# A retimed first stage: x tiles asked for ahead of outputs, one weight group and the key gathers later, the u products at other positions

## The chip, the cores and the metric

The kernel runs on 8 cores of one Trainium2 chip as one program, each core with its own prompt sequence and four decode samples. The metric is the device time of the slowest core, in microseconds.

## The reference, cut to what matters

The reference is one inference step of a decoder layer. The change touches only its first part: the norm, the combined projection with its rotary part, and the first scores of the decode samples against their paged keys.

```python
hn = rmsnorm(x, lw['norm_mix'])
proj = hn @ lw['w_in']                       # columns: q | k | v | u, 512 each
q = proj[..., :D_ATT]; k = proj[..., D_ATT:2*D_ATT]; v = proj[..., 2*D_ATT:3*D_ATT]
u = proj[..., 3 * D_ATT:]                    # input of the S5 state-space half
q = rope_partial(q, pos); k = rope_partial(k, pos)
# decode samples: s = q . k over 8192 cached keys per sample, read through a page table
# outputs, among others: k and v of every prompt row and sample
```

## The kernel before, in words

The program has stages with a barrier between them (`stage_end`: every engine waits for every other). The first, `entry_stage`, is the one that changes. It handles 17 tiles of rows in a fixed order that is written out by hand for each engine: position 0 is the tile of the 4 decode samples, positions 1 to 16 are prompt tiles of 128 rows. Position p means: the x tile is loaded into one of three buffers (`sp_x`, SyncE's queue); ScalarE sums its squares (`act_square`); GpSimd makes the inverse root (`pool_root`); VectorE scales it into bf16 `xb` (`dve_xb`); TensorE transposes it into `ptr` (`pe_turn_x`); ScalarE copies that to `hnB` (`act_hn`); TensorE multiplies by weight groups 0 and 1 (q and k, into `pqk`) and 2 (v, into `pvu`) in `pe_qkv`; ScalarE copies to `qkf` and `vf`; VectorE rotates q and k in `qkf` in place (`dve_rope`); ScalarE casts to `qkb`; TensorE transposes q and k into `ptq`; ScalarE copies that to `qkT`. k and v go out to memory from `qkf` and `vf` (SyncE's queue), which have two buffers each, so position p waits until the outputs of position p-2 have left.

Three other jobs ride along.

- The u product: `pe_u(b)` multiplies weight group 3 by four tiles at once, four groups of 8 matmuls into the two `pvu` buffers that v uses too, each copied out by ScalarE into `uTd`. `pe_u_samples` does it for the samples.
- The state-space powers: `dve_sum(k)`, three VectorE operations for each of eight powers, and `act_spread(k)`, two ScalarE copies each into `bT`.
- The first 16 key tiles of the first sample: `pool_gather_k` asks for 1 MB of cache rows by an indirect DMA on GpSimd's queue into one of two `kt_early` buffers; `dve_key` multiplies by the query `qb_early` in place (L139) and reduces (L140). A buffer is asked for again only after its reduction.

Which position carries which of these is set by small tables: `KEYS_AT[p]` lists key tiles, `POWERS_AT` and `SPREAD_AT` powers. The engines run their lists strictly in order and meet through semaphores. The four weight groups (`winb`, cast from f32 to bf16 on the way) come through GpSimd's queue; x, outputs, constants and `qb_early` (8 KB written out and read back as 128 copies of a row) through SyncE's.

## Time and profile before

| what | value |
|---|---|
| time, median of 3 runs | 1193.8 us (1193.29 to 1199.45) |
| the profiled execution's own time | 1201.75 us |
| its span, slowest core (core 0) | 1200.2 us |
| spans of the eight cores | 1177.0 to 1200.2 us |
| PE, DVE, ACT, POOL busy, share of the span | 81%, 68%, 48%, 33% |
| first stage on core 0, from the start to the first instruction behind its barrier | 189.7 us |

The span runs from a core's first to its last instruction; 1.55 us of the profiled execution lie around it. That execution was 8 us above the median of the timed runs, so differences are carried over from it, not its level. The busy shares are averages over all stages; the first stage is some 16% of the span.

### The profile page before, as it was taken

The page shows a single profiled execution, that of the slowest core. Times are in us where ns is not written, and L with a number is a line of the kernel's source. Part 1 is how long each engine was busy: PE and PEld are TensorE (multiplying, and loading weights), DVE is VectorE, ACT ScalarE, POOL GpSimd, SP SyncE. Part 2 cuts the span into 40 slices and gives each one's busy share as a digit, 9 for nine tenths or more (in the row PEclk, how much of TensorE's full clock was granted, in tenths as well). Part 3 has the DMA queues.
Part 4 walks back from the last instruction along what each step waited for, and adds up shares of the span by engine and source line. Part 5 has one row for each costly group of instructions (what it writes and reads, how often), then busy time and mean ns, then how long its engine had stood idle before and what let it go on. Part 6 is the DMA issues. An engine that isn't in the chain of part 4 may idle for free.

```text
span 1200.2 us, 18345 instructions; the slowest of 8 cores (1177.0 to 1200.2 us)
## 1 busy us (share of the span) xinstructions
PE 973.5 (81%) x6248; PEld 506.7 (42%) x6248; DVE 819.0 (68%) x1181; ACT 578.9 (48%) x1057; POOL 401.3 (33%) x343
## 2 busy tenths in 40 slices
PE   2789895465466677767788889999999999999997
PEld 1334443233223343444444445545555555444443
DVE  6769898557657878779848769887766666422222
ACT  3766657453235667767873235444443434211111
POOL 4336444356533335335500066991002210000000
PEclk9979897578877878879899989999999999999999
DMA  8857765577389779769835897997228992232221
GB/s 186 201 185 237 259 208 166 94 119 155 88 199 231 204 198 219 202 172 217 232 125 191 226 275 204 206 233 140 36 55 149 162 174 53 82 123 105 105 105 54
DMA packets 61721, 197.38 MB, mean 164 GB/s; under 512 B 9872, under 2 KB 19600, under 8 KB 52928
## 3 DMA queue, kind: packets, MB, share of 16 engines
q0 software_dynamic: 29520, 133.22, 49.4%
q1 hardware_dynamic: 32112, 63.01, 15.7%
q8 instruction: 53, 0.87, 0.3%
q14 instruction: 36, 0.29, 0.1%
HBM read 232.71 MB, written 29.62 MB: 219 GB/s over the span
## 4 chain that ended last, share of the span: by engine, by line
PE 54%; DVE 16%; issue 9%; DMA 9%; ACT 6%; POOL 4%; another core or an unknown queue 1%; SPq 1%; ACTq 0%; DVEq 0%; POOLq 0%
PE opx L1963 13%; PE opx L1870 8%; PE opx L1875 6%; PE optr L1875 5%; PE fpa L1870 4%; PE opx L1728 3%; DVE s_kt L139 3%; PE psO L1359 2%; DMA wup<-w_up 2%; PE pqk L312 2%; DVE l_sc L140 2%; ACT eE L1407 2%; DMA winb<-w_in 2%; DMA kt_early<-cache_k,s_idx 2%; PE psS L1341 1%
## 5 line engine op out<-in xcount | busy, mean ns | idle before, releaser
L1963 PE MATMUL opx<-wdb,mT 128*128 128x512 bf16 (+1 forms) x748 | 161.7, 379 | 1.7 <-DVE cbuf L1919 1.7
L1407 ACT ACTIVATE eE<-psS 128x1024 bf16<-128x1024 f32 (+3 forms) x160 | 141.2, 895 | 43.1 <-PE psS L1347 18.3
L1359 PE MATMUL psO<-vA,eE 128*128 128x129 bf16 x1088 | 106.0, 246 | 56.4 <-ACT eE L1407 49.8
L1359 PEld LDWEIGHTS psO<-vA,eE 128*128 128x128 bf16 x1088 | 78.3, 110 | 92.5 <-issue 91.1
L1870 PE MATMUL opx<-hn2T,wup 128*128 128x412 bf16 (+1 forms) x584 | 113.9, 337 | 3.1 <-DMA wup<-w_up 3.1
L1963 PEld LDWEIGHTS opx<-wdb,mT 128*128 128x128 bf16 (+1 forms) x748 | 72.5, 97 | 90.8 <-issue 2.5
L1889 ACT ACTIVATE cbuf<-opx,f_cvb,f_cvw 128x410 f32<-128x410 f32 (+1 forms) x73 | 50.6, 693 | 119.5 <-PE opx L1870 114.9
L1875 PE MATMUL opx<-hn2T,wup 128*128 128x410 bf16 (+1 forms) x448 | 86.9, 336 | 0.0
L1970 ACT ACTIVATE djunk<-dxt 128x1024 bf16<-128x1024 f32 (+1 forms) x17 | 18.0, 1057 | 137.7 <-DVE dxt L1978 137.7
L1875 PE MATMUL optr<-hn2T,wup 128*128 128x410 bf16 (+1 forms) x432 | 83.8, 336 | 0.0
L1978 DVE TENSOR_TENSOR dxt<-dxt,opx 128x1024 f32<-128x1024 f32 (+1 forms) x17 | 20.7, 1221 | 91.6 <-PE opx L1963 91.6
L114 POOL DMA_INDIRECT s_kt<-cache_k,s_idx x34 | 50.6, 1487 | 83.9 <-DVE l_sc L140 76.8
L1870 PEld LDWEIGHTS opx<-hn2T,wup 128*128 128x128 bf16 x584 | 55.3, 97 | 49.9 <-issue 6.8
L1812 POOL DMA_DIRECT2D wup<-w_up x38 | 20.9, 560 | 158.5 <-PE optr L1875 105.1
L140 DVE TENSOR_REDUCE l_sc<-s_kt 128x32 f32<-128x2048 f32 x32 | 73.1, 2286 | 1.1
L139 DVE TENSOR_TENSOR s_kt<-s_kt,s_qbc 128x2048 f32<-128x2048 f32 x32 | 73.1, 2284 | 0.2 <-DVE l_sself L1241 0.2
L1915 DVE SCALAR_TENSOR_TENSOR cbuf<-opx,f_cvw,cbuf 128x410 f32<-128x410 f32 (+1 forms) x73 | 46.8, 641 | 37.0 <-ACT cbuf L1889 36.4
L1341 PE MATMUL psS<-qkT 64*128 64x512 bf16 (+3 forms) x320 | 65.4, 404 | 6.7 <-ACT eE L1407 3.8
L1532 POOL TENSOR_TENSOR l_kt<-l_kt,l_qbc 128x2048 f32<-128x2048 f32 x14 | 63.8, 4565 | 0.6 <-PE optr L1875 0.4
L1894 ACT ACTIVATE cbuf<-cbuf 128x410 f32<-128x410 f32 (+1 forms) x110 | 59.1, 537 | 3.0 <-DVE cbuf L1919 2.1
L1728 PE MATMUL opx<-wob,mixT 128*128 128x512 bf16 x256 | 60.5, 392 | 0.0
L1870 PE MATMUL fpa<-hn2T,wup 128*128 128x412 bf16 (+1 forms) x296 | 58.7, 341 | 1.0 <-DVE cbuf L1919 0.8
(332 smaller groups left out, 1905.5 us busy)
## 6 DMA issues: line engine op xcount, KB each, us to landing
wup<-w_up POOLq DMA_DIRECT2D x38, 512.0 KB
xt<-xp SPq DMA_DIRECT2D x16, 512.0 KB
oxt<-xp SPq DMA_DIRECT2D x16, 512.0 KB, 6.1
xscr<-oxt SPq DMA_DIRECT2D x16, 512.0 KB, 8.1
dxt<-xscr SPq DMA_DIRECT2D x16, 512.0 KB, 3.3
o_yp<-dxt SPq DMA_DIRECT2D x16, 512.0 KB, 2.8
wdb<-w_down POOLq DMA_DIRECT2D x22, 256.0 KB, 11.0
winb<-w_in POOLq DMA_DIRECT2D x4, 1024.0 KB, 12.8
```

The source lines that it names most:

```text
L114: g.pool.indirect_dma_start(out=bufs[T % n][:].rearrange("p a b -> p (a b)"), out_offset=None, in_=g.cache_k, in_offset=bass.IndirectOffse ...
L139: g.dve.tensor_tensor(out=kt[:], in0=kt[:], in1=qb[:].unsqueeze(1).to_broadcast([128, 4, 512]), op=ALU.mult)._wait_ge(g.k_kt[T % 4], 16 * ...
L140: g.dve.reduce_sum(out=g.sc[:, jj * 4:(jj + 1) * 4, :], in_=kt[:].rearrange("p t (a d) -> p t a d", d=64), axis=AX.X)._wait_ge(g.k_prod, T ...
L1341: a = pe.matmul(b_[:, c, qlo:512], lhsT=kT[64 * c:64 * c + 64, h, kb * 128:(kb + 1) * 128], rhs=qT[64 * c:64 * c + 64, h, QB * 512 + qlo:Q ...
L1359: a = pe.matmul(accO(i), lhsT=eE[m % 2][:, c, qt * 128:(qt + 1) * 128], rhs=vA[:, kb, h, :], start=first, stop=(kb == 4 * QB + qt), skip_g ...
L1407: act.activation(out=eE[m % 2][:, :, qlo:512], in_=bank["qk", m, 0][:, :, qlo:512], func=AF.Exp, scale=0.125)._wait_ge(s_qk, 2 * m + 2).th ...
L1532: pool.tensor_tensor(out=kt[:], in0=kt[:], in1=late.qbc[:].unsqueeze(1).to_broadcast([128, 4, 512]), op=ALU.mult)._wait_ge(g.k_kt[T % 4], ...
L1728: m = pe.matmul(px[i % 2][:n, hf, :], lhsT=mixT[:, kc, c0:c0 + n], rhs=wob[:, kc, hf * 512:(hf + 1) * 512], start=(kc == 0), stop=(kc == 7))
L1870: m = pe.matmul(pa[x % 3][:, :nb + 2], lhsT=wup[0][WBUF[sn]][:, kc, k * 128:(k + 1) * 128], rhs=hn2T[:, kc, c0:c0 + nb + 2], start=(kc == ...
L1875: m = pe.matmul(pg[x % 4][:, :nb], lhsT=wup[1][WBUF[sn]][:, kc, k * 128:(k + 1) * 128], rhs=hn2T[:, kc, 2 + c0:2 + c0 + nb], start=(kc == ...
L1894: act.activation(out=cbuf[(x - 1) % 4][:, :n1], in_=cbuf[(x - 1) % 4][:, :n1], func=AF.Silu)._wait_ge(s_tap, x).then_inc(s_sl, 1)
L1963: m = pe.matmul(px[i % 2][:n, hf, :], lhsT=mT[:, fc, c0:c0 + n], rhs=wdb[:, fc, hf * 512:(hf + 1) * 512], start=(fc == 0), stop=(fc == NFC ...
```

## The change

SyncE: x tiles 3 and 4 are asked for at once (without waiting for weight group 2), x(p+5) ahead of the outputs of position p where x(p+4) was before, and `qb_early` is loaded in position 1, behind that position's outputs. GpSimd: weight group 0 is asked for first of all, and only group 1 waits for the norm weights `gmx`; one memset of `bT` goes behind the first two roots; group 3 and the causal mask `negm` are asked for in position 1, the first two key gathers in position 2. ScalarE: the columns' exponentials and sines come ahead of the first squares, `hn(3)` ahead of `square(4)`, and the spreads are thinned over positions 2 to 6. VectorE: one power each in positions 2 to 5; key tiles 0 and 1 at positions 4 and 5, 2 and 3 at 6, 5 and 6 at 9. The u products stand at positions 6, 9, 12, 16 where they were at 4, 8, 12, 16, those of the samples at 6.

```diff
-KEYS_AT = [[]] * 4 + [[0, 1], [2], [3], [4], [5, 6], [7], [8], [9], [10, 11], [12], [13], [14], [15]]
-POWERS_AT = {2: (4, 5), 3: (6, 7)}
-SPREAD_AT = {3: (4, 5), 4: (6, 7)}
+KEYS_AT = [[]] * 4 + [[0], [1], [2, 3], [4], [5], [6, 7], [8], [9], [10, 11], [12], [13], [14], [15]]
+POWERS_AT = {2: (4,), 3: (5,), 4: (6,), 5: (7,)}
+SPREAD_AT = {2: (2,), 3: (3,), 4: (4, 5), 5: (6,), 6: (7,)}
+U_AT = {6: 0, 9: 1, 12: 2, 16: 3}
...
@@ sp_all
-            sp_x(3)
-            sp.wait_ge(s_w[2], 16)
-            sp_x(4)
+            sp_x(3), sp_x(4)
             for p, (c0, n) in enumerate(ORDER_IN):
-                if 1 <= p and p + 4 < 17:
-                    sp_x(p + 4)
+                if p + 5 < 17:
+                    sp_x(p + 5)
                 sp.wait_ge(s_vu, USE["v", p] + 1)
...
                 if p == 0:
-                    sp_first_query(g, s_ks)
+                    sp.wait_ge(s_ks, 1)
+                    sp.dma_start(out=g.qscr, in_=g.qsf[:, :]).then_inc(g.k_qscr, 16)
+                elif p == 1:
+                    sp.wait_ge(g.k_qscr, 16)
+                    sp.dma_start(out=g.qb_early[:], in_=AP(g.qscr.tensor, 0, [[0, 128], [1, 512]])).then_inc(g.k_qb, 16)
@@ pool_all
             g.own_pool.up(pool.memset(half[:], -0.5))
+            pool_w(0)
             pool.memset(bT[0:64, :, :, :, 16:32], 0.0)._wait_ge(g.own_pool.h, g.own_pool.n).then_inc(s_bz, 1)
             pool.wait_ge(s_gmx, 16)
-            pool_w(0), pool_w(1)
-            pool.memset(bT[64:128, :, :, :, 0:16], 0.0).then_inc(s_bz, 1)
-            pool.wait_ge(s_bz, 2)
+            pool_w(1)
+            pool.wait_ge(s_bz, 1)
             pool_root(0), pool_root(1)
-            pool.memset(g.vA[:, :, :, 128:129], 1.0)
+            pool.memset(bT[64:128, :, :, :, 0:16], 0.0)._wait_ge(s_r, 2).then_inc(s_bz, 1)
+            pool.memset(g.vA[:, :, :, 128:129], 1.0)._wait_ge(s_bz, 2)
...
             pool.wait_ge(s_w[1], 16)
-            pool_w(3)
-            pool.dma_start(out=g.negm[:], in_=g.trimask).then_inc(g.s_tri, 16)
             pool_root(3)
...
                 if p == 1:
-                    pool.wait_ge(s_w[3], 16)
+                    pool_w(3)
+                    pool.dma_start(out=g.negm[:], in_=g.trimask).then_inc(g.s_tri, 16)
+                if p == 2:
                     pool_gather_k(g, 0, g.kt_early), pool_gather_k(g, 1, g.kt_early)
@@ pe_all
-                if p == 4:
+                if p == 6:
                     pe_u_samples()
-                if p % 4 == 0:
-                    pe_u(p // 4 - 1)
+                if p in U_AT:
+                    pe_u(U_AT[p])
@@ act_all
             g.act_columns(0)
+            g.act_columns(1)
             act_square(0), act_square(1)
-            g.act_columns(1)
...
+            act_hn(3)
             act_square(4)
-            act_spread(2), act_spread(3)
             for p in range(2, 17):
-                if p < 16:
+                if 2 < p < 16:
                     act_hn(p + 1)
```

Three places in the order of the built programs. First ScalarE where position 2 begins; `hnB<-ptr` is `act_hn(3)`, `junk,rr<-xt` is `act_square`, `bT<-tmp` a spread, the first row is `qkb` of position 1. Before:

```order
L412 ACTIVATE qkb<-qkf 128x1024
L373 ACTIVATE junk,rr<-xt 128x1024
L392 ACTIVATE bT<-tmp_60 64x2x16x16 x2
L392 ACTIVATE bT<-tmp_61 64x2x16x16 x2
L378 ACTIVATE hnB<-ptr 128x8x128
L401 ACTIVATE qkf<-pqk 128x1024
```

The same place on ScalarE with the change:

```order
L408 ACTIVATE qkb<-qkf 128x1024
L374 ACTIVATE hnB<-ptr 128x8x128
L369 ACTIVATE junk,rr<-xt 128x1024
L397 ACTIVATE qkf<-pqk 128x1024
L404 ACTIVATE vf<-pvu 128x512
L378 ACTIVATE qkT<-ptq 128x8x128
L369 ACTIVATE junk,rr<-xt 128x1024
L408 ACTIVATE qkb<-qkf 128x1024
L388 ACTIVATE bT<-tmp_60 64x2x16x16 x2
```

The two spreads that stood ahead of `qkf` of position 2 now stand behind it, one at the end of position 2 and one in position 3. Second GpSimd's queue from position 1 on; `vA<-vf` is the copy of v, the two `rr` rows a root. Before:

```order
L272 CAST vA<-vf 128x4x128
L246 TENSOR_SCALAR rr<-rr 128x1
L247 TENSOR_TENSOR rr<-rr,e_half 128x1
L114 DMA kt_early_65<-cache_k,s_idx 128x2048
L114 DMA kt_early_66<-cache_k,s_idx 128x2048
L272 CAST vA<-vf 128x4x128
```

The same place on GpSimd with the change:

```order
L266 CAST vA<-vf 128x4x128
L241 TENSOR_SCALAR rr<-rr 128x1
L242 TENSOR_TENSOR rr<-rr,e_half 128x1
L245 DMA winb<-w_in 128x4096
L276 DMA negm<-trimask 128x128
L266 CAST vA<-vf 128x4x128
L241 TENSOR_SCALAR rr<-rr 128x1
L242 TENSOR_TENSOR rr<-rr,e_half 128x1
L106 DMA kt_early_65<-cache_k,s_idx 128x2048
L106 DMA kt_early_66<-cache_k,s_idx 128x2048
```

Weight group 3 and the mask now stand ahead of the first gathers on this queue, and the gathers one position later. Third TensorE at position 4, from the transposition of x (`ptr`) on. Before:

```order
L293 MATMUL ptr<-idb,xb 128x128 x8
L312 MATMUL pqk<-winb,hnB 128x512 x16
L318 MATMUL pvu<-winb,hnB 128x512 x8
L302 MATMUL ptq<-idb,qkb 128x128 x8
L334 MATMUL pvu<-hnS,winb 128x4 x32
L326 MATMUL pvu<-hnB,winb 128x512 x32
L293 MATMUL ptr<-idb,xb 128x128 x8
```

The same place on TensorE with the change:

```order
L289 MATMUL ptr<-idb,xb 128x128 x8
L308 MATMUL pqk<-winb,hnB 128x512 x16
L314 MATMUL pvu<-winb,hnB 128x512 x8
L298 MATMUL ptq<-idb,qkb 128x128 x8
L289 MATMUL ptr<-idb,xb 128x128 x8
L308 MATMUL pqk<-winb,hnB 128x512 x16
L314 MATMUL pvu<-winb,hnB 128x512 x8
```

The u products of the samples (x32, 4 columns) and of the first block (x32, 512 columns) have left position 4; they come two positions later.

## Rows read from the trace of the kernel before

**Rows 1.** Spans and mean granted clock by core, 3 of 8.

```profile
core 0: 1200.2 us, clock 0.909
...
core 2: 1199.4 us, clock 0.906
core 3: 1197.0 us, clock 0.911
```

**Rows 2.** Who waited for whom, core 0, 0 to 190: total, times, longest.

```profile
DVE rtmp L474 <- ACT qkf L401: 14.5, 5, 7.8
...
ACT junk L373 <- DMA xt<-xp: 10.6, 4, 3.8
```

**Rows 3.** Timeline of ScalarE, core 0: start, us, instruction, idle before.

```profile
40.37 1.06 ACT L412 ACTIVATE qkb<-qkf 128x1024 bf16<-128x1024 f32 x1
...
43.46 2.57 ACT L392 ACTIVATE bT<-tmp 64x512 bf16<-64x512 f32 x4
...
46.97 1.02 ACT L401 ACTIVATE qkf<-pqk 128x1024 f32<-128x1024 f32 x1
...
66.39 1.02 ACT L401 ACTIVATE qkf<-pqk 128x1024 f32<-128x1024 f32 x1
...
91.24 1.00 ACT L378 ACTIVATE hnB<-ptr 128x1024 bf16<-128x1024 bf16 x1
...
97.16 1.02 ACT L378 ACTIVATE hnB<-ptr 128x1024 bf16<-128x1024 bf16 x1
```

**Rows 4.** Timeline of VectorE, core 0.

```profile
49.66 0.68 DVE L487 TENSOR_TENSOR tm<-raw_bcq,fbr 128x512 f32<-128x512 f32 x1
...
87.17 0.42 DVE L474 TENSOR_TENSOR rtmp<-qkf,rope 128x256 f32<-128x256 f32 x1 [7.78 <-ACT qkf L401]
...
88.37 2.28 DVE L139 TENSOR_TENSOR kt_early<-kt_early,qb_early 128x2048 f32<-128x2048 f32 x1
...
92.89 1.27 DVE L461 SCALAR_TENSOR_TENSOR xb<-xt,rr,gmx 128x1024 bf16<-128x1024 f32 x1
...
100.49 1.27 DVE L461 SCALAR_TENSOR_TENSOR xb<-xt,rr,gmx 128x1024 bf16<-128x1024 f32 x1
...
108.13 1.27 DVE L461 SCALAR_TENSOR_TENSOR xb<-xt,rr,gmx 128x1024 bf16<-128x1024 f32 x1
...
120.67 1.27 DVE L461 SCALAR_TENSOR_TENSOR xb<-xt,rr,gmx 128x1024 bf16<-128x1024 f32 x1
...
126.33 2.29 DVE L139 TENSOR_TENSOR kt_early<-kt_early,qb_early 128x2048 f32<-128x2048 f32 x1 [3.19 <-DMA kt_early<-cache_k,s_idx]
```

**Rows 5.** Timeline of GpSimd, core 0.

```profile
189.70 2.66 POOL L731 MEMSET wC<- 128x3072 bf16 x1 [7.84 <-ACTq L74]
```

**Rows 6.** Timeline of TensorE, core 0.

```profile
34.82 1.89 PE L348 MATMUL pvu<-winb,hnS 128*4 128x512 bf16 x8 [1.90 <-DMA winb<-w_in]
...
88.39 3.62 PE L312 MATMUL pqk<-winb,hnB 128*128 128x512 bf16 x16
```

**Rows 7.** DMA issues, core 0, 0 to 220: KB each, median us to landing.

```profile
winb<-w_in POOLq DMA_DIRECT2D x4, 1024.0 KB, 12.8
...
qb_early<-qscr SPq DMA_DIRECT2D x1, 256.0 KB, 6.5
```

**Rows 8.** Windows of the first 10 us, core 0: engines, clock, DMA share, GB/s.

```profile
0.00:5.00 5.00, 0.00 (x0) 0.00 (x0) 2.12 (x2) 1.50 (x2) 4.04 (x10) 1.00 0.18 56
5.00:10.00 5.00, 0.00 (x0) 0.00 (x0) 2.02 (x14) 1.15 (x2) 1.14 (x2) 1.00 0.79 214
```

**Rows 9.** Timeline of ScalarE, core 3.

```profile
39.26 1.06 ACT L412 ACTIVATE qkb<-qkf 128x1024 bf16<-128x1024 f32 x1
...
61.23 1.02 ACT L401 ACTIVATE qkf<-pqk 128x1024 f32<-128x1024 f32 x1
```

**Rows 10.** The chain that ended last, core 0, two pieces.

```profile
46.06 14.68 DMA xt<-xp
...
116.63 9.68 DMA kt_early<-cache_k,s_idx
```

More of the change, by code:

```diff
@@ L99, in dve_index @@
     g.dve.tensor_copy(out=f2(g.idx), in_=g.k_pff[:, 0:n])._wait_ge(o.h, o.n).then_inc(g.k_idx, 1)
-def sp_first_query(g, s_ks):
-    g.sp.wait_ge(s_ks, 1)
-    g.sp.dma_start(out=g.qscr, in_=g.qsf[:, :]).then_inc(g.k_qscr, 16)
-    g.sp.wait_ge(g.k_qscr, 16)
-    g.sp.dma_start(out=g.qb_early[:], in_=AP(g.qscr.tensor, 0, [[0, 128], [1, 512]])).then_inc(g.k_qb, 16)
 def pool_gather_k(g, T, bufs):
@@ L202, in entry_stage @@
             USE["v", p] = len(USE)
-            if p == 4:
+            if p == 6:
                 USE["us"] = len(USE)
-            if p and p % 4 == 0:
+            if p in U_AT:
                 for cu in range(4):
-                    USE["u", p // 4 - 1, cu] = len(USE)
+                    USE["u", U_AT[p], cu] = len(USE)
         hn = lambda p: hnB[(p - 1) // 4 % 2][:, :, (p - 1) % 4 * 128:(p - 1) % 4 * 128 + 128] if p else hnS[:]
@@ L361, in pe_all @@
                 pe_turn_qk(p - 1)
-                if p == 4:
+                if p == 6:
                     pe_u_samples()
-                if p % 4 == 0:
-                    pe_u(p // 4 - 1)
+                if p in U_AT:
+                    pe_u(U_AT[p])
             pe_turn_qk(16)
@@ L444, in act_all @@
                     act_spread(k)
-                if p == 4:
+                if p == 6:
                     u = USE["us"]
                     act.activation(out=g.uS[:].rearrange("p a b -> p (a b)"), in_=pvu[u % 2][:, 0:16], func=AF.Copy)._wait_ge(s_pvu, u + 1).then_inc(s_vu, 1)
-                if p % 4 == 0:
-                    b = p // 4 - 1
+                if p in U_AT:
+                    b = U_AT[p]
                     if b == 0:
```

## The prediction, made before the changed kernel ran

> **What bounds the stage now.** The first stage alone changes, and everything behind its barrier starts when it ends: at 189.7 us on core 0 [rows 5]. I read its waits first. VectorE's largest in the stage is for `qkf`, the copy of q and k by ScalarE: 14.5 us in five waits [rows 2]. Behind ScalarE stand late x tiles (10.6 us in four) [rows 2]; the chain follows one of them for 14.68 us from its request at 46.06 [rows 10]. The timelines say how these add up. ScalarE ends `qkb(1)` at 41.4, but starts `qkf(2)` only at 46.97, since `square(4)` waits for its x and two spreads (2.57) lie between [rows 3]; `qkf(4)` starts at 66.39 [rows 3]. On core 3 the same copy starts at 61.23 [rows 9]: no late x there. Then `pe_u(0)` at position 4 holds back position 5, and VectorE stands 7.78 us before `rope(5)` at 87.17 [rows 4]. From then on VectorE is the bound. A position with one key takes 7.64 (100.49 to 108.13), one with two 12.54 (to 120.67) [rows 4], where TensorE's q and k product takes 3.62 of it [rows 6]. The exception is the key behind a double position: a gather needs 9.68 from request to landing [rows 10], and key 7 waits 3.19 for it [rows 4].
>
> So what the change can give lies between 41 and 108 us. Position 8 begins on VectorE at 108.13 [rows 4] with keys 0 to 4 done, before and after the change alike, and from there to position 12 both lists hold one double and three single positions, then the same. What is gained at the start of position 8 is the gain of the stage, unless a wait is added later.
>
> **The start, up to 41 us: nothing, -1 to +1.** Weight group 0 is asked for at about 1.5 us and finds idle DMA engines: their share is 0.18 in the first 5 us and 0.79 in the next [rows 8], 5.2 us of idle time, of which I count those behind 3.7 us, about 1.7, as won. But the engines carry more before group 2 lands: x(4) and x(5), 1 MB at the 214 GB/s of the second window [rows 8], at least 2.5 us at rates like these when shared less well, where before part of group 3 was in the way for about 1.5. The two cancel, and group 2 ends this part: TensorE waits for it until 34.82 [rows 6]. Moving the sines and a memset changes what stands idle anyway. I take 0.
>
> By the Trainium skill (DMA: Bandwidth & Descriptors, "Anatomy of one DMA") a GpSimd transfer costs some 2.0 us plus its bytes by 436 GB/s, so 4.4 us for 1 MB. The row has 12.8 from request to landing of a group [rows 7], so here the sharing decides, not the transfer; by the page's figure the start would gain 3 us more and the mask (below) would never be late.
>
> **Positions 2 to 4.** One ScalarE position lasts at most 5.9 us (`hn` at 91.24 to the next at 97.16, a short wait included) [rows 3]; a spread adds 2.57/2 = 1.3 [rows 3]. After the change `hn(3)` (0.9) and `square(4)` (1.1, x long there) follow `qkb(1)`, so `qkf(2)` starts at 43.4 instead of 46.97. Two positions with one spread each are 2 x 7.2: `qkf(4)` starts at 57.8 instead of 66.39, 8.6 earlier. On core 3 only the spreads and not x were in the way; its `qkb(1)` stands at 39.26 [rows 9] where core 0's is at 40.37 [rows 3], so the same walk gives 57.8 - 1.1 = 56.7 against 61.23: 4.5 earlier.
>
> **Positions 4 to 7, core 0.** VectorE, with xb 1.2, rope 1.2 (87.17 to 88.37), key 4.5 (88.37 to 92.89), power 3 x 0.7 = 2.1 [rows 4]: rope(4) at 58.8, power 6, key 0: 66.6. Position 5 (xb, rope, power 7, key 1) is 9.0: 75.6. Position 6 (xb, rope, two keys) is 11.4: 87.0. There the u product now stands. ScalarE reaches it after qkb(6) at 79.0 and the last spread, 80.5; one of four u groups is done by then, and three remain of 1.8 each (half of the 3.62 for 16 matmuls [rows 6]): 85.9; transposition and q, k product 4.1, copy 1.0: rope(7) can start at 91.0, where VectorE was ready at 88.2. The 7.78 of before has become 2.8. Key 4 is asked for after key 2 (82.5), and lands 9.7 + 0.7 later, 92.9: hardly behind the rope. Position 8 begins at 97.4. Ropes beside GpSimd's copies run longer; I add 0.6: 98.0, against 108.13.
>
> **What the moves cost.** Group 3, the mask and the gathers now go onto GpSimd's queue at about 45, 45.5 and 48, while `qb_early` (6.5 us to land [rows 7]) and outputs use the same engines. (a) The mask lands behind group 3; with the 12.8 of [rows 7] that is 58, and VectorE wants it at 55.5, ahead of xb(6): xb(6) then ends at 59.2 against 57.8 for `qkf(4)`, 0.4 at rope(4). Bounds 0 and 3. (b) k(2) must have left before `qkf(4)` at 57.8; it is behind `qb_early` and x(7) on SyncE's queue, and the chain's 14.68 for an x asked for in such a crowd [rows 10] would make it 62: bounds 0 and 4. (a) and (b) delay the same moment; together I take 1.5, nearer to no stall because x(5) and x(6) are gone from the crowd. (c) Gather 0 stands behind group 3: 48 + 9.7 [rows 10] is 57.7 if nothing is ahead, 57.8 + 9.7 = 67.5 if its data start only when the group has landed; wanted at 62. Bounds 0 and 5.5; group 3 has most of its time behind it by 48, so I take 0. So position 8 begins at 99.5: the stage of core 0 is 8.6 shorter.
>
> Key tiles come under no new limit: with every gather at 9.68 a buffer's cycle is 4.5 + 0.7 + 9.7 = 14.9 for two keys, eight of them from 62 on end at 181, when the stage ends anyhow.
>
> **The sum.** Core 0: 1200.2 - 8.6 = 1191.6. Core 3: 4.5 less the same 1.5 is 3.0: 1197.0 - 3.0 = 1194.0. Core 2 has 1199.4 [rows 1] and I put its gain between, about 6.5: 1192.9. The slowest core is then core 3 and the span falls from 1200.2 to 1194.0, 6.2 us. The profiled execution took 1201.75, 8 above the median of 1193.8; I carry the difference over: 1193.8 - 6.2 = 1187.6. A measurement of this kernel can tell about 0.5%, 6.0 us, from no change.
>
> **Rivals.**
> 1. The crowd eats it. (a), (b) and (c) at their upper bounds don't add, but 4 to 5 us at rope(4) or key 0, where I took 1.5, leave core 0 some 5.5 and core 3 nothing: the slowest core is at 1197, 3 less than 1200.2, and the time 1191. For it: the engines are already nearly full after 46 us, as the 14.68 of x(6) says [rows 10]. Against it: two x tiles less.
> 2. The start moves too. If group 0's early landing pulls group 2 ahead by 3 us, `qkf(2)` follows, and all of the stage: 1184. For it: 5.2 us of idle DMA [rows 8]. Against: VectorE's powers and ropes run without a gap up to there, so at most 1 to 2 would be used.
> 3. No effect: the u product at position 6 with a spread and the samples ahead of it costs as much as at 4, and the stall only moves. Then rope(7) waits 7 instead of 2.8, position 8 begins 4 later and core 3 gains nothing (1197, so 3 less), and if other cores lose some of theirs, 1193. Against: at position 6 VectorE has two keys to cover it.
> 4. Slower: the first gather lands late. It stands behind group 3 on one queue. It decides when it lands after about 71 on core 0 (62 + 8.6) and 65 on core 3. Each us beyond goes into the stage of that core. At 75 on all cores, core 3 loses 9 and ends at 1206, 6 more than 1200.2: 1200. The Trainium skill (same page, "Queues, rings and completion order") has each engine take turns between queues packet by packet, so a gather on GpSimd's queue does not pass group 3, and SyncE's outputs take half of the turns. Against it: the upper bound of (c) is 67.5, which costs core 3 some 2.5 beyond its gain and core 0 nothing.
>
> **Chances.** The forecast (stage shorter by 5 to 10 on core 0, 1184.5 to 1190): 0.42. Rival 1: 0.25. Rival 2: 0.12. Rival 3: 0.11. Rival 4: 0.10. Faster by over 0.5% is rival 2 and most of the forecast's case, with a part of the others: 0.52; within 0.5% 0.37; slower 0.11. The forecast's own range is 1184.5 to 1190. The whole range goes from 1180, under rival 2, to 1195.5, above rivals 1 and 3; rival 4 lies outside.
>
> **What would show it.** Right: no wait of `junk` for x after 40 us; `qkf(2)` at 43 to 44 and `qkf(4)` at 57 to 60 on core 0; rope(7) waiting 2 to 4 for `qkf`; xb(10) at 98 to 101 on all cores, which now lie closer together; barrier at 180 to 182 on core 0. Wrong: a wait of VectorE for the mask over 3, a wait of `qkf` for `o_kp` over 3, a wait of key 0 for its gather, or weight group 2 later than 36.

## The result, and the profile after

The changed kernel takes 1209.24 us (median of 13 runs, 1200.58 to 1291.46), the kernel before beside it 1199.97 (13 runs, 1193.29 to 1306.86). The ratio of the runs in which no die lost clock is 1.0078, 95% interval 1.0048 to 1.0109: slower by some 0.8%, where a gain of 0.5% was forecast. (A part of all executions of either kernel runs with one die at a lower clock and takes longer; ratios and profiles leave these out, medians don't.) The profiled execution took 1201.2 us.

The two profiled executions don't show it: that of before took 1201.75 us, and its slowest core lies at the same span [rows 1] as this one's. Spans and granted clock of the kernel after:

```profile
core 0: 1199.6 us, clock 0.912
...
core 2: 1197.9 us, clock 0.912
core 3: 1195.1 us, clock 0.919
```

What the change touches is the first stage, and there all eight cores agree. GpSimd's timeline of core 0 (start, us, instruction, idle before) at the barrier, 189.70 before [rows 5]:

```profile
195.22 2.66 POOL L727 MEMSET wC<- 128x3072 bf16 x1 [7.83 <-ACTq L74]
```

The same row read on each core gives the table's last column; its means over the eight cores carry less noise than one run's time, and I judge most experiments by them.

| mean of 8 cores, us (lowest to highest) | xb(3) starts | qkf(4) starts | xb(10) starts | stage ends |
|---|---|---|---|---|
| before | 36.4 | 63.3 (60.8 to 66.4) | 104.5 | 185.0 (181.1 to 189.7) |
| after | 40.4 | 70.4 (68.1 to 73.1) | 112.5 | 192.5 (190.0 to 195.7) |

The stage is 7.5 us longer; 7.5 of 1200 is 0.6%, within the interval. From xb(10) to the barrier it is 80.5 before and 80.0 after, so all of the loss arises before xb(10). Who waited for whom on core 0 up to the barrier (total, times, longest), the view of [rows 2]:

```profile
ACT qkf L397 <- DMA o_kp<-qkf: 9.8, 1, 9.8
DVE rtmp L470 <- ACT qkf L397: 9.3, 4, 6.3
...
DVE negm L509 <- DMA negm<-trimask: 5.6, 1, 5.6
ACT junk L369 <- DMA xt<-xp: 5.0, 1, 5.0
```

VectorE's waits for `qkf` fell from 14.5 to 9.3, as was wanted. So did those for late x tiles, from 10.6 to 5.0: behind 40 us none is left, and the 5.0 is one wait for x(1) at the start, which was 3.80 before (`square(1)` starts at 16.05 in place of 10.31). The first and third rows are new: ScalarE waits 9.8 us for an output to leave, VectorE 5.6 for the mask. On the eight cores they are 7.5 to 11.6 and 3.9 to 6.3. The chain that ended last names three transfers (start, length):

```profile
2.38 11.88 DMA gmx<-nmix
...
14.81 12.80 DMA winb<-w_in
...
51.71 19.30 DMA o_kp<-qkf
```

The chain of before ran over an x tile (14.68) and a key gather [rows 10]; the norm weights stood in it too, with 5.84 us. Now they take 11.88, and the chain runs over k of position 2, which takes 19.30 us to leave. ScalarE's timeline shows what that holds up; the first row is `qkb(0)`, the others `qkf(2)`, (3) and (4):

```profile
39.46 1.06 ACT L408 ACTIVATE qkb<-qkf 4x1024 bf16<-4x1024 f32 x1 [4.99 <-DVE qkf L473]
...
47.10 1.01 ACT L397 ACTIVATE qkf<-pqk 128x1024 f32<-128x1024 f32 x1
...
54.38 1.02 ACT L397 ACTIVATE qkf<-pqk 128x1024 f32<-128x1024 f32 x1
...
71.14 1.02 ACT L397 ACTIVATE qkf<-pqk 128x1024 f32<-128x1024 f32 x1 [9.75 <-DMA o_kp<-qkf]
```

`qkf(2)` starts where it did before (46.97, [rows 3]) although two spreads and the late x tile are gone from ahead of it: ScalarE waits 4.99 us for VectorE at `qkb(0)`, and from there to `qkf(2)` it works without a gap. And `qkf(4)` is at 71.14 instead of 66.39 [rows 3]. VectorE's timeline, against [rows 4]:

```profile
16.30 1.27 DVE L457 SCALAR_TENSOR_TENSOR xb<-xt,rr,gmx 4x1024 bf16<-4x1024 f32 x1 [6.49 <-POOL rr L242]
...
19.52 2.38 DVE L97 CAST k_p<-k_p 128x65 f32<-128x65 int32 x1
...
64.64 0.20 DVE L509 TENSOR_SCALAR negm<-negm 128x128 bf16<-128x128 bf16 x1 [5.57 <-DMA negm<-trimask]
...
72.34 0.42 DVE L470 TENSOR_TENSOR rtmp<-qkf,rope 128x256 f32<-128x256 f32 x1 [6.30 <-ACT qkf L397]
...
107.56 0.42 DVE L470 TENSOR_TENSOR rtmp<-qkf,rope 128x256 f32<-128x256 f32 x1 [1.57 <-ACT qkf L397]
...
113.29 1.27 DVE L457 SCALAR_TENSOR_TENSOR xb<-xt,rr,gmx 128x1024 bf16<-128x1024 f32 x1
```

The last row but one is rope(7): the wait of 7.78 that the u product at position 4 cost [rows 4] has become 1.57. That part of the change works, and a wait of 6.30 at rope(4) has come ahead of it. TensorE's wait for weight group 2, which ended at 34.82 [rows 6]:

```profile
36.45 2.94 PE L344 MATMUL pvu<-winb,hnS 128*4 128x512 bf16 x8 [4.54 <-DMA winb<-w_in]
```

The same eight matmuls took 1.89 before [rows 6]. The granted clock of TensorE differs in the windows of 37 to 39 us (third number from the end), before and then after:

```profile
37.00:39.00 2.00, 2.00 (x21) 1.00 (x19) 2.00 (x4) 1.93 (x4) 0.00 (x0) 1.00 0.97 146
```

```profile
37.00:39.00 2.00, 2.00 (x7) 0.47 (x4) 1.93 (x5) 0.00 (x0) 0.00 (x0) 0.53 0.03 12
```

0.53 is near the lower of the clock's two levels, 1.2 of 2.4 GHz. With the change all eight cores have 0.50 to 0.61 there, after waits of 3.7 to 4.5 us for group 2; before, after waits of 1.4 to 2.7, six have 1.00 and two 0.62 and 0.64.

The windows of [rows 8] (last columns: DMA share, GB/s), and the DMA issues of 40 to 75 us (KB each, median us to landing) against [rows 7]:

```profile
0.00:5.00 5.00, 0.00 (x0) 0.00 (x0) 2.12 (x1) 1.39 (x2) 3.83 (x11) 1.00 0.49 48
5.00:10.00 5.00, 0.00 (x0) 0.00 (x0) 4.14 (x23) 1.98 (x6) 0.91 (x1) 1.00 0.93 159
```

```profile
winb<-w_in POOLq DMA_DIRECT2D x1, 1024.0 KB, 15.5
qb_early<-qscr SPq DMA_DIRECT2D x1, 256.0 KB, 12.3
negm<-trimask POOLq DMA_DIRECT2D x1, 32.0 KB, 15.8
```

So two places are suspect: the start (group 0 ahead of `gmx`), and the stretch from 47 to 70 us, where group 3, the mask, `qb_early`, outputs, two x tiles and two gathers are asked for within 9 us.

### The profile page after: what moved, and what is told of

It reads as the page before. It is cut to its first block, busy times and chain, and to the rows that moved or that the text cites. A ratio compares the mean times of both kernels' runs of the same rounds, so it can differ in the third digit from the quotient of the medians.

```text
span 1199.6 us, 18299 instructions; the slowest of 8 cores (1187.7 to 1199.6 us)
## 1 busy us (share of the span) xinstructions
PE 965.5 (80%) x6204; PEld 505.1 (42%) x6248; DVE 823.0 (69%) x1181; ACT 578.9 (48%) x1057; POOL 397.4 (33%) x343
## 4 chain that ended last, share of the span: by engine, by line
PE 53%; DVE 17%; issue 10%; DMA 9%; ACT 6%; POOL 3%; SPq 1%; another core or an unknown queue 0%; ACTq 0%; DVEq 0%; POOLq 0%
PE opx L1959 13%; PE opx L1866 8%; PE opx L1871 6%; PE optr L1871 5%; PE fpa L1866 4%; PE opx L1724 3%; PE psO L1355 3%; DVE s_kt L131 3%; PE pqk L308 2%; DMA wup<-w_up 2%; DVE l_sc L132 2%; DMA z_v<-cache_v,s_idx 2%; ACT eE L1403 2%; PE psS L1337 2%; DMA o_kp<-qkf 2%
## 5 line engine op out<-in xcount | busy, mean ns | idle before, releaser
L1355 PE MATMUL psO<-vA,eE 128*128 128x129 bf16 x1088 | 104.5, 244 | 53.6 <-ACT eE L1403 50.4
L131 DVE TENSOR_TENSOR s_kt<-s_kt,s_qbc 128x2048 f32<-128x2048 f32 x32 | 73.1, 2285 | 0.2 <-DVE l_sself L1237 0.2
## 6 DMA issues: line engine op xcount, KB each, us to landing
winb<-w_in POOLq DMA_DIRECT2D x4, 1024.0 KB, 13.4
```

Source lines behind the costliest of these rows:

```text
L131: g.dve.tensor_tensor(out=kt[:], in0=kt[:], in1=qb[:].unsqueeze(1).to_broadcast([128, 4, 512]), op=ALU.mult)._wait_ge(g.k_kt[T % 4], 16 * ...
L1355: a = pe.matmul(accO(i), lhsT=eE[m % 2][:, c, qt * 128:(qt + 1) * 128], rhs=vA[:, kb, h, :], start=first, stop=(kb == 4 * QB + qt), skip_g ...
```

## The experiments

Theory W: group 3's megabyte in that stretch makes the output of k(2) late. Rivals: Q, that `qb_early` ahead of k(2) on SyncE's queue does it; X, that the x tile asked for ahead of outputs does; the mask; and that the start alone accounts for the loss. Line numbers differ by up to 8 between the kernels. All stage numbers are means over the eight cores of one profiled run.

**The start as before.**

```diff
@@ pool_all
-            pool_w(0)
             pool.memset(bT[0:64, ...
             pool.wait_ge(s_gmx, 16)
-            pool_w(1)
-            pool.wait_ge(s_bz, 1)
+            pool_w(0), pool_w(1)
+            pool.memset(bT[64:128, :, :, :, 0:16], 0.0).then_inc(s_bz, 1)
+            pool.wait_ge(s_bz, 2)
             pool_root(0), pool_root(1)
-            pool.memset(bT[64:128, ...
```

> The changed kernel with GpSimd's start as before: weight group 0 asked for behind the norm weights together with group 1, both memsets of bT where they were. All else as changed. In the changed kernel the norm weights landed at 14.3 us (8.2 before), VectorE's cast of the page table took 2.38 us beside the memset (0.18 before), and xb(3) began at 40.7 (36.9 before); the first stage ended at 192.5 us in the mean of the cores (185.0 before). Theory S (the start counts in full): xb(3) back at 37, the stage 3 to 4 us shorter than changed in the mean of the cores, about 189. Theory C (the crowd of transfers behind 45 us decides and only moves ahead with it): the start is back but the wait of qkf(4) for the output of k grows by what the start gives, since group 3, the mask, qb_early and the outputs are asked for earlier by the same amount and each other's distance stays; the stage shorter by at most 1. Time against before: S 1.003 to 1.005, C 1.007.

Ratio to before 1.0026 (0.9992 to 1.0060). xb(3) came back to 36.7 (40.4 in the changed kernel), but the stage only to 190.1. The windows and the wait on core 0:

```profile
5.00:10.00 5.00, 0.00 (x0) 0.00 (x0) 3.43 (x23) 2.52 (x6) 2.17 (x3) 1.00 0.88 266
```

```profile
64.41 1.02 ACT L396 ACTIVATE qkf<-pqk 128x1024 f32<-128x1024 f32 x1 [5.24 <-DMA o_kp<-qkf]
```

The output wait is still 5.1 to 11.3 on the cores, 7.4 on the mean, so the second cause stands by itself. Of the 3.7 us won at xb(3), 3.5 are left at xb(10) and 2.4 at the barrier.

**Group 3 and the mask back at their old place.**

```diff
@@ pool_all
             pool.wait_ge(s_w[1], 16)
+            pool_w(3)
+            pool.dma_start(out=g.negm[:], in_=g.trimask).then_inc(g.s_tri, 16)
             pool_root(3)
...
                 if p == 1:
-                    pool_w(3)
-                    pool.dma_start(out=g.negm[:], in_=g.trimask).then_inc(g.s_tri, 16)
```

> The changed kernel with weight group 3 and the mask asked for where they were before, behind the landing of group 1; the first two gathers stay in position 2 and the start stays changed. In the changed kernel VectorE waited 5.6 us for the mask and ScalarE 9.8 us for the output of k(2) before qkf(4). Theory W (group 3 in the crowd is the cause): no wait for the mask, the wait for k(2) under 2 us, qkf(4) at 61 to 63 instead of 71.1 on core 0, stage shorter than changed by 8 in the mean of the cores (192.5 to 184 or 185). Rival Q (qb_early, 128 reads of one row on the queue that k(2) stands on, is the cause): the wait for k(2) stays over 6 us and the stage is shorter by under 4.

The stage ends at 183.0, 9.5 us sooner; `qkf(4)` starts at 60.3 to 61.4, with an output wait of 0.4 at most, and the mask is never waited for. On core 0:

```profile
60.34 1.02 ACT L396 ACTIVATE qkf<-pqk 128x1024 f32<-128x1024 f32 x1
```

The gathers and `qb_early` still stand where the change put them. That is W, and the start alone can't account for the loss. Two of its runs, 1194.65 and 1189.82, count for a ratio, too few for an interval. The same kernel with more runs, for its time:

> The changed kernel with group 3 and the mask alone put back, once more with more rounds, since its first look gave a stage 9.5 us shorter than the changed kernel (183.0 against 192.5) and no interval. By the stage it should stand 8 us under the changed kernel and 1 to 2 under the kernel before: ratio 0.998 to 1.000. If the stage's end does not carry to the time, the ratio stays at 1.003 or more.

Stage 184.1, ratio 1.0014 (0.9968 to 1.0059): a stage 1 to 2 us shorter than before would give 0.998 to 0.999, which lies inside. Against the changed kernel's 1.0078 most of the loss is gone, though the two intervals still touch; the stage, at 183.0 and 184.1 against 192.5, says it clearly.

**Both put back.** The two diffs together.

> Both of the above together: start of GpSimd as before and weight group 3 and the mask as before; the x requests, the gathers in position 2, qb_early in position 1, the u products and the tables as changed. My walk of the prediction without its start and its crowd terms gives the stage end on core 0 at 180 to 182, 192.5 to 181 in the mean of the cores: 4 us shorter than before, time 0.995 to 0.998 of before. If the two causes do not add (theory C above), the stage ends at 184 to 185, no better than before.

Stage 183.2, between the 181 and the 184 to 185 expected, and no shorter than with group 3 alone back. Against that kernel xb(3) is 3.4 us sooner (36.9 for 40.3), `qkf(2)` only 1.0 (45.6 for 46.6) and xb(10) 0.6: what the start gives at xb(3) is mostly gone two positions on. The runs that count for a ratio, 1191.4 and 1191.7, are too few for an interval. Core 0 now gives the walk of the prediction without group 3 in the crowd:

```profile
59.02 1.02 ACT L395 ACTIVATE qkf<-pqk 128x1024 f32<-128x1024 f32 x1
```

```profile
95.56 0.43 DVE L468 TENSOR_TENSOR rtmp<-qkf,rope 128x256 f32<-128x256 f32 x1 [3.10 <-ACT qkf L395]
...
101.29 1.28 DVE L455 SCALAR_TENSOR_TENSOR xb<-xt,rr,gmx 128x1024 bf16<-128x1024 f32 x1
```

These are `qkf(4)`, rope(7) and xb(10). Forecast were 57.8, 91.0 after a wait of 2.8, and 98.0 before the moves' cost.

**The tables alone**, on the kernel before: keys, powers, spreads, `hn(3)` first, u at 6, 9, 12, 16; all requests as before.

```diff
-KEYS_AT = [[]] * 4 + [[0, 1], [2], [3], [4], [5, 6], ...
+KEYS_AT = [[]] * 4 + [[0], [1], [2, 3], [4], [5], [6, 7], ...
-POWERS_AT = {2: (4, 5), 3: (6, 7)}
-SPREAD_AT = {3: (4, 5), 4: (6, 7)}
+POWERS_AT = {2: (4,), 3: (5,), 4: (6,), 5: (7,)}
+SPREAD_AT = {2: (2,), 3: (3,), 4: (4, 5), 5: (6,), 6: (7,)}
+U_AT = {6: 0, 9: 1, 12: 2, 16: 3}
@@ act_all
+            act_hn(3)
             act_square(4)
-            act_spread(2), act_spread(3)
```

> The kernel before with the tables and the u products of the change alone (keys, powers, spreads, u at 6, 9, 12, 16, hn(3) ahead of square(4)); every transfer asked for as before. If the order on the engines gives the gain and the requests the loss, this has the walk's gain less the late x tiles of before (10.6 us in four waits on core 0, 5.1 in two on core 3): stage end in the mean of the cores 182 to 183, time 0.996 to 0.999 of before. Rival: with u at position 6 behind a spread and the samples the stall only moves, and the stage ends at 185 to 187.

Stage 184.5, ratio 0.9975 (0.9934 to 1.0017): no gain that can be measured. `qkf(2)` starts at 42.93 on core 0, where the prediction has 43.4, and then the late x tiles, which stay, take the gain back:

```profile
ACT junk L374 <- DMA xt<-xp: 11.1, 4, 3.6
DVE rtmp L475 <- ACT qkf L402: 7.9, 3, 3.5
```

**Group 3 late, with x as before.** To that kernel one group of requests is moved: group 3 and the mask in position 1 and the gathers in position 2, with x asked for as before.

```diff
@@ pool_all
-            pool_w(3)
-            pool.dma_start(out=g.negm[:], in_=g.trimask).then_inc(g.s_tri, 16)
             pool_root(3)
...
                 if p == 1:
-                    pool.wait_ge(s_w[3], 16)
+                    pool_w(3)
+                    pool.dma_start(out=g.negm[:], in_=g.trimask).then_inc(g.s_tri, 16)
+                if p == 2:
                     pool_gather_k(g, 0, g.kt_early), pool_gather_k(g, 1, g.kt_early)
```

> The kernel before with the tables and u positions of the change (its requests for x as before), plus one more part: group 3 and the mask asked in position 1 and the gathers in position 2. By theory W (group 3 in that stretch makes the output of k(2) late by itself) a wait for o_kp of 4 us or more and a mask wait appear, qkf(4) comes later than the 58.2 to 65.7 us of the kernel with the tables alone, and the stage ends some 5 us later than its 184.5. By the rival theory X (the output is late because the x tile is asked for ahead of it in SP's queue) there is no o_kp wait over 1 us here and the stage stays near 184.5.

Stage 191.5 against 184.5: 7.0 us from this step, so X falls. The gathers move with group 3 here; that they cost nothing without it is read from the runs with group 3 back, in which they stay late. Its waits on core 0:

```profile
DVE rtmp L475 <- ACT qkf L402: 14.2, 5, 6.2
ACT junk L374 <- DMA xt<-xp: 9.8, 2, 6.2
ACT qkf L402 <- DMA o_kp<-qkf: 7.1, 2, 4.1
```

The expectation held for the stage and not for every core: on four of them the output wait is under 4 us (0.7 to 3.4), and there x tiles carry the cost (up to 12.5 in all). The group delays whatever shares the engines with it; which request that is depends on their order. The mask wait was 0 to 2.6.

**Group 3 in position 4**, behind the gathers, and the mask at its old place.

```diff
                 if p == 1:
-                    pool_w(3)
-                    pool.dma_start(out=g.negm[:], ...   (moved ahead of pool_root(3))
...
+                if p == 4:
+                    pool_w(3)
```

> The changed kernel with the mask asked at its old place and weight group 3 in position 4, behind the gathers. Theory W (what is asked for between 47 and 54 us delays the output of k(2) because group 3's megabyte lies in it): with the group gone from that stretch the wait of qkf(4) for o_kp falls from 9.8 us on core 0 (7.5 to 11.6 over the cores) to under 3, no mask wait, qkf(4) near 61 us, and the stage ends near 184 on the mean of the cores (192.5 in the changed kernel). If group 3 costs whatever is near it wherever it is asked for, a wait of a few us for an output or a key turns up behind position 4 and the mean stays over 188. Rival theory Q (the transfer of qb_early and the gathers do it, not the group): the o_kp wait stays over 6 us.

`qkf(4)` 61.3, stage 185.0, 7.5 us sooner than in the changed kernel. The output wait is 0 to 1.3 on seven cores; one core has 6.7 in two, at later positions. The price elsewhere is small, on core 0 among the keys (4.0 in five waits with the group early):

```profile
DVE kt_early L131 <- DMA kt_early<-cache_k,s_idx: 9.0, 6, 3.3
```

**`qb_early` one position later.**

```diff
@@ sp_all
-                elif p == 1:
+                elif p == 2:
                     sp.wait_ge(g.k_qscr, 16)
```

> The changed kernel with one transfer moved: qb_early goes out in position 2, behind the outputs of that position, and not ahead of them. Theory Q (qb_early, 12.3 us from issue to landing in the changed kernel, stands ahead of the output of k(2) on SP's queue and makes it late): the o_kp wait of qkf(4) on core 0 falls from 9.8 us to 3 or 4 and the stage ends some 5 us sooner (near 187 on the mean, from 192.5). Theory W (the bytes of group 3 on the shared engines make it late): the wait stays over 6 us and the stage near 191.

The wait is 5.8 on core 0 (9.75 in the changed kernel) and 6.4 on the mean (9.3): none on core 3, where `qkf(4)` waits 6.6 for TensorE instead, 5.8 to 8.5 on the others. The stage ends at 192.2. The chain of core 0:

```profile
50.71 15.82 DMA o_kp<-qkf
```

Core 0's 5.8 lies under the 6 that I had set for W, yet above Q's 3 to 4. `qb_early` has a share of the lateness, some 3.5 of the 19.3 us of that transfer, and the end of the stage doesn't show it.

**The mask alone back.**

```diff
@@ pool_all
+            pool.dma_start(out=g.negm[:], in_=g.trimask).then_inc(g.s_tri, 16)
             pool_root(3)
...
                     pool_w(3)
-                    pool.dma_start(out=g.negm[:], in_=g.trimask).then_inc(g.s_tri, 16)
```

> The changed kernel with only the mask asked at its old place; group 3 and the gathers stay at their new ones. The mask wait (5.6 us on core 0, 3.9 to 6.3 over the cores) goes to 0. If the two waits add, the stage ends 4 to 5 us sooner, near 188. If the output of k(2) sets the pace whatever the mask does, as I think, the o_kp wait stays at 8 to 11 us and the stage at 191 to 193.

```profile
58.65 1.02 ACT L397 ACTIVATE qkf<-pqk 128x1024 f32<-128x1024 f32 x1 [3.42 <-DMA o_kp<-qkf]
...
74.00 1.02 ACT L397 ACTIVATE qkf<-pqk 128x1024 f32<-128x1024 f32 x1 [8.58 <-DMA o_kp<-qkf]
```

The mask isn't waited for, the output wait is 9.5 to 12.0, and the stage ends at 195.1, not sooner. VectorE's 5.57 for the mask lay beside ScalarE's 9.75 for the output; without it VectorE's waits for `qkf` are 16.3 on the mean in place of 9.8. Why the stage is even 2.6 longer, 2 more than expected, isn't settled: on two of the cores `qkf(3)` waits now too, and two profiles of one kernel differ by 1.1 in the stage's mean (183.0 and 184.1).

**The memset ahead of the roots again**, group 0 still first.

```diff
@@ pool_all
             pool_w(1)
-            pool.wait_ge(s_bz, 1)
+            pool.memset(bT[64:128, :, :, :, 0:16], 0.0).then_inc(s_bz, 1)
+            pool.wait_ge(s_bz, 2)
             pool_root(0), pool_root(1)
```

> The changed kernel with the memset of the upper half of bT back ahead of the first roots (and that of vA straight behind them); group 0 is still asked for first. It splits the late start (xb(3) cast at 40.7 us, 36.9 before). If the memset beside the page-table cast is what costs (2.4 us for a cast of 0.18), the cast is short again and xb(3) comes 1.5 to 2.5 us sooner, near 38.5. If it is the late landing of gmx (11.9 us from its issue, 5.8 before) alone, xb(3) stays within 0.7 us of 40.7 and gmx still lands near 14. The stage's end moves by less than that in either case, since the output of k(2) holds qkf(4) behind it.

GpSimd's and VectorE's timelines of core 0:

```profile
14.41 0.54 POOL L245 DMA_DIRECT2D winb<-w_in  x1 [8.50 <-DMA gmx<-nmix]
```

```profile
19.56 1.27 DVE L457 SCALAR_TENSOR_TENSOR xb<-xt,rr,gmx 4x1024 bf16<-4x1024 f32 x1 [9.74 <-POOL rr L242]
...
22.78 0.19 DVE L97 CAST k_p<-k_p 128x65 f32<-128x65 int32 x1
```

The first idea falls: the cast is short again, but xb(3) comes at 42.0, later than 40.4, and the stage ends at 195.0, 2.4 later, where less was expected. `gmx` still lands near 14, and the memset (3.51) now stands between it and the roots. So the late `gmx` is the cause of the late start, and putting the memset behind the roots softened it. The cast still has its share in the changed kernel: of the 3.8 us at xb(3) on core 0, 1.2 are there at the first xb (16.30 against 15.06) and 2.2 are the longer cast (2.38 against 0.18), with VectorE busy from there to xb(3) but for 0.5 us. In this run the first xb of core 0 is 3.3 us later than in the changed kernel, and its xb(3) only 1.0.

**x(4) held for group 2, all else as with both put back.**

```diff
@@ sp_all
-            sp_x(3), sp_x(4)
+            sp_x(3)
+            sp.wait_ge(s_w[2], 16)
+            sp_x(4)
```

> The changed kernel with three things as before: the start on GpSimd (group 0 behind gmx, the memset ahead of the roots), group 3 and the mask behind group 1's landing, and x(4) asked for only when group 2 has landed. What is left of the change is the x tiles asked ahead of outputs, the tables and the u products. By my account of the loss (late gmx at the start; group 3 in the stretch from 47 to 54 us) both are gone, and group 2 no longer shares with x(4): xb(4) near 44.5 us (45.1 to 47.8 in the kernel with both put back), qkf(4) near 58, the stage near 181.5 on the mean of the cores (185.0 in the kernel before, 183.2 with both put back), and the time 3 to 4 us under the kernel before (ratio 0.997). If x(4) isn't what makes group 2 late, xb(4) stays at 46 and the stage at 183. If the forecast of the prediction (8.6 us off core 0, 3.0 off the others' leader) was right but for these terms, the ratio is near 0.995.

Ratio 0.9951 (0.9921 to 0.9981): faster than before. Stage 182.4, `qkf(4)` 58.7, xb(4) 45.6 against 46.3 with x(4) asked for at once: later than the 44.5 expected, so x(4) explains only part of that delay. TensorE's wait for group 2 falls from 3.6 to 1.8 us on the mean, and its first eight matmuls behind it from 2.9 to 2.2. The stage's 0.8 us less than with both put back is within what two profiles of one kernel differ by.

**The roots first as well**, group 0 behind `gmx`.

```diff
@@ pool_all
             pool_w(0), pool_w(1)
-            pool.memset(bT[64:128, :, :, :, 0:16], 0.0).then_inc(s_bz, 1)
-            pool.wait_ge(s_bz, 2)
+            pool.wait_ge(s_bz, 1)
             pool_root(0), pool_root(1)
+            pool.memset(bT[64:128, :, :, :, 0:16], 0.0)._wait_ge(s_r, 2).then_inc(s_bz, 1)
```

> The same with one part of the changed start kept: the first two roots go ahead of the upper half's memset, while group 0 stays behind gmx. With the late gmx gone the roots end by 10 us and the first xb starts near 11.5 (15.06 before); the page-table cast may again take 2.4 us beside the memset. If the start's chain matters, xb(3) comes 1 to 2 us sooner than in the kernel with the start as before (35.8 to 37.7) and so does the stage. If xb(3) waits for the landing of its x tile or the weights by then, nothing moves: xb(3) within 1 us of it, the same stage.

Ratio 0.9908 (0.9875 to 0.9942), the lowest of all. VectorE's first xb and the cast on core 0, then TensorE's first wait:

```profile
11.12 1.27 DVE L457 SCALAR_TENSOR_TENSOR xb<-xt,rr,gmx 4x1024 bf16<-4x1024 f32 x1 [2.25 <-POOL rr L244]
...
14.34 2.38 DVE L97 CAST k_p<-k_p 128x65 f32<-128x65 int32 x1
```

```profile
20.87 3.57 PE L344 MATMUL pqk<-winb,hnS 128*4 128x512 bf16 x8 [5.30 <-DMA winb<-w_in]
```

xb(0) is 2.4 us sooner than in the kernel ahead of it (13.53), and TensorE waits the longer for group 0 (5.30; 2.11 there). VectorE waits 1.71 us at xb(2) for a root that stands behind the request for group 2, so xb(3) stays at 37.7 (37.3 there) and the stage at 182.1. So its stage, 2.9 us or 0.2% shorter than before, gives no reason for a better ratio than 0.9951; the two intervals overlap, and whether it really is faster than that kernel stays open. Both beat the kernel before.

| kernel | stage ends | minus before | ratio of times |
|---|---|---|---|
| after | 192.5 | +7.5 | 1.0078 (1.0048 to 1.0109) |
| start as before | 190.1 | +5.1 | 1.0026 (0.9992 to 1.0060) |
| group 3 and mask back | 183.0, 184.1 | -2.0, -0.9 | 1.0014 (0.9968 to 1.0059) |
| both back | 183.2 | -1.8 | too few runs |
| tables alone | 184.5 | -0.5 | 0.9975 (0.9934 to 1.0017) |
| both back, x(4) held | 182.4 | -2.6 | 0.9951 (0.9921 to 0.9981) |
| and roots first | 182.1 | -2.9 | 0.9908 (0.9875 to 0.9942) |

## Why the prediction was wrong

Slower had a chance of 0.11. The forecast was 1187.6 us and the top of the range 1195.5, both carried over from 1193.8; the kernel took 0.8% more than the one before. By its own steps:

**The walk over positions 2 to 7 held in the main.** With the tables alone `qkf(2)` is at 42.93 on core 0 (43.4 forecast). With group 3 and the start back, `qkf(4)` is at 59.0 (57.8) and rope(7) waits 3.10 (2.8). But from `qkf(4)` to rope(7) the walk has 33.2 us and the run 36.5, so xb(10) comes at 101.3, not at 98.0 (99.5 with costs). That is 6.8 sooner than before, not 8.6. The stage ends at 181.4, 8.3 sooner, since 1.5 us more are won behind xb(10), which the walk did not have. In the changed kernel itself rope(7) waits 1.57, and ScalarE waits for no x tile after 40 us. Two readings of the start were off too: 3.8 of the 10.6 us of late x tiles are the wait for x(1) at 10 us, which the walk can't win, and core 3 did have a late x tile ahead of `qkf(2)`, by 2.2 us.

That the forecast's ratio (1187.6 to 1193.8, 0.9948) lies near the 0.9951 of the kernel with x(4) held is in part luck: its stage is only 2.6 us shorter on the mean, 0.2%. By core, the stage of core 0 ends at 181.2, 8.5 sooner (8.6 forecast), but that of core 3 at 179.8, 1.3 sooner (3.0 forecast), and cores 1 and 5, on which little x was late before, end later than before (184.4 for 183.8, 184.1 for 181.1).

**The start was mis-sized.** It was given -1 to +1 and cost 3.8 at xb(3) of core 0 (40.74 against 36.92), 4.0 on the mean. The first step that failed is "finds idle DMA engines": the share was read as room, and group 0's 1 MB was moved into it without asking what else wants these engines next. That is `gmx`, whose transfer begins at 2.38, when the issue of group 0 (1.71 to 2.38) ends, and it gates the first xb. Group 0 first: `gmx` takes 10.6 to 12.0 over the cores; group 0 behind it, in the kernel with the start as before: 4.8 to 6.1. Since group 1 waits for `gmx` on GpSimd, it is asked for at 14.81 in place of about 9.5. The sign "weight group 2 later than 36" was listed, and came (36.45).

The second is "The two cancel", which set x(4) and x(5) against the part of group 3 that was in the way. Means over the eight cores, us:

| kernel | group 2's first product | its 8 matmuls | `qkb(0)` starts | `qkf(2)` starts |
|---|---|---|---|---|
| before | 34.2 | 2.1 | 35.1 | 46.6 |
| tables alone | 34.4 | 1.9 | 35.5 | 43.5 |
| after | 35.5 | 3.1 | 39.1 | 46.7 |
| start as before | 36.2 | 2.7 | 35.4 | 45.5 |
| both back | 36.0 | 2.9 | 35.6 | 45.6 |
| both back, x(4) held | 35.1 | 2.2 | 36.1 | 44.9 |

In the changed kernel `qkb(0)`, held up by VectorE's late start, sets `qkf(2)`. With group 0 behind `gmx` again, `qkb(0)` is back, and `qkf(2)` comes only 1.2 us sooner: group 2 still lands late, with x tiles asked for at once, and TensorE, after its longer wait, runs the first products behind it at the lower clock, a term that the sum didn't have. Holding x(4) gives 0.7 more. What makes up the last 1.4 us to the tables alone isn't separated.

**Term (b) was the larger one**: "bounds 0 and 4" for the output of k(2), really 9.75. The upper bound was worked out from an x tile's 14.68 [rows 10], which gave 62 for its landing; it took 19.30 from 51.71, because the request came 4.4 us later than that sum had it (62 - 14.68 is 47.3; `qkf(2)` was 3.7 late) and because the row was read from a stretch with no weight group in it. In the kernel before, group 3 was asked for at 29.16, and its 12.8 us [rows 7] were over when that x tile was asked for at 46.06. A bound for a crowd must be read where the crowd is alike, and here the same sentence that bounded it moved 1 MB into it. "x(5) and x(6) are gone from the crowd" was counted in its favour and weighed less.

The kernels with group 3 at its old place show the size: 0 to 1.4 us of output wait, and the stage 8.4 to 9.5 us sooner. So this is the step that decides.

**Term (a)**, the mask, bounds 0 to 3, is 5.57 on core 0. By the run with the mask early it adds nothing to the other, as the prediction said ("delay the same moment").

**The sum follows.** `qkf(2)` 3.7 later than forecast (47.10 for 43.4), then 9.75 of waiting, is 13.4, and `qkf(4)` at 71.14 is 13.3 behind 57.8. From there to xb(10) the walk had 40.2 (57.8 to 98.0) and the run has 42.2. So the stage of core 0 is 5.5 longer, where 8.6 shorter was forecast, and the four cores whose `qkf(4)` had been at 60.8 to 61.6 lose more, 6.2 to 14.7 us: core 3 goes from 181.1 to 193.5.

**The rivals.** Rival 1, the crowd, is the mechanism, at more than twice its size: it was held to 4 to 5 us, and it argued from how full the engines are and not from how long a 256 KB output takes behind and beside 1 MB. Rival 4 had the sign and the wrong place: the first gathers aren't waited for, key 0 starts at 75.76 with its gather landed, because everything ahead was later still. Rival 2 put a gain on the start, and it was a loss.

By the Trainium skill (DMA: Bandwidth & Descriptors, "Anatomy of one DMA"), with 2.0 us plus the bytes by 436 GB/s, the group ahead of the mask takes 4.4 us, an estimate, and the mask would not be late. The trace has 15.8 from the mask's request to its landing and 15.5 for the group ahead of it, and the measurement decides.

## What to carry to other kernels

Before a large load is moved into idle time of the DMA engines, list what is asked for next and what gates the first work: a transfer behind or beside a 1 MB group took much longer here (`gmx` 11.9 us for 5.8, a 256 KB output 19.3), and a double buffer whose output must leave turns that into a stall of the compute chain. Take the bound of a transfer's time from a stretch that holds the same requests, not from another one. And undo each moved request by itself: here group 3 late cost 8.4 to 9.5 us of the stage, and group 0 first 3.5 us at xb(3) but at most 0.9 at the barrier once group 3 was back. With both put back and x(4) held, the rest of the change makes the stage 2.6 to 2.9 us shorter than before; the ratios are 0.9951, whose interval just reaches that, and 0.9908, whose interval doesn't, and why isn't known. Last, when one limit is taken away, read what waits next: behind the late start stood the late weight group.

## What the runs showed of the hardware

Three things were not expected. First, the view counts a casting weight group (f32 to bf16) by what it writes, 1 MB of the 2 MB read: on core 0 before, from 0 to 40 us, four groups and the mask stand as 4.20 MB on GpSimd's queue, and their packets take 62.4% of the engines' time, where SyncE's 3.14 MB take 25.2%, so 1.9 times the time for a counted MB. That is near the factor of two; no run shows whether something else slows a casting transfer as well. From 5 to 10 us core 0's engines are busy 0.93 at 159 GB/s with group 0 first, and 0.88 at 266 GB/s with it behind `gmx`; over the kernels 152 to 188 against 209 to 267. A low rate beside a full share need not mean a slow engine then.

Second, VectorE's page-table cast of 128x65 takes 2.38 us beside GpSimd's memset and 0.18 or 0.19 without. With the change it ends at 21.90, the memset (18.34, 3.51 long) at 21.85; in the kernel with the roots first 16.72 and 16.67. It ends 0.05 us behind the memset both times. This is what the Trainium skill (SBUF — State Buffer, "Who interferes with whom") describes for an operation of VectorE in a two-port mode and one of GpSimd: whichever starts first keeps the shared ports for its whole instruction, and the other blocks fully. Here the trace agrees. What it costs depends on what waits next: 2.2 us of VectorE's busy chain in the changed kernel, and nothing in the kernel with the roots first, where VectorE waits 1.71 us for a root at xb(2) anyhow.

Third, what a late group delays is not fixed: outputs on all cores of the changed kernel, with x asked for ahead; more the x tiles on some cores with x behind. Which of the requests in such a crowd loses wasn't forecast by any theory here and stays open.
